# Moving the scattered writes of the inverted blocks from SyncE's queue to ScalarE's

## The edit

The eight scattered writes and their two waits leave `move_blocks`, which SyncE's queue runs between the weight loads. A new function, `scatter_rows`, holds them; ScalarE runs it at the event ("block", SUB + 8), which is ("block", 24). The semaphore `rv_out`, its count, the read of `rows_t` into `tc` (step 4, ahead of tile AQV + 11 = 25) and the rest stay.

```diff
--- before.py
+++ after.py
@@ -724,12 +724,6 @@
             elif step == 1:
                 sp.wait_ge(sem("blk_out"), 16 * 2 * NB)
                 sp.dma_start(blk_a[:], blocks_a).then_inc(sem("blk_in"), 16)
-            elif step < 4:
-
-                made, to, of = (("tv_made", rows_t, tv), ("rv_made", rows_r, blk_a))[step - 2]
-                sp.wait_ge(sem(made), 1)
-                for b in range(NB):
-                    sp.dma_start(to[b].rearrange("i n j -> n i j"), of[NUH * b:NUH * b + NUH].rearrange("n (i j) -> n i j", j=BLK)).then_inc(sem("rv_out"), 16)
             elif step == 4:
                 sp.wait_ge(sem("rv_out"), 16 * 2 * NB)
                 sp.dma_start(tc[:].rearrange("p n j -> p (n j)"), rows_t.rearrange("b i n j -> (b i) (n j)")).then_inc(sem("tc_in"), 16)
@@ -756,7 +750,7 @@
                     for g in range(3):
                         n = a[f"cw{g}"].shape[0]
                         sp.dma_start(o[f"win{g}"], a[f"cw{g}"][n - o[f"win{g}"].shape[0]:, :]).then_inc(sem("out_done"), 16)
-            steps_at = {AQV: (-1,), AQV + 2: (0, 1), AQV + 8: (2, 3), AQV + 11: (4,)}
+            steps_at = {AQV: (-1,), AQV + 2: (0, 1), AQV + 11: (4,)}
             for w in range(AK, Q0 + RAW):
                 for step in steps_at.get(w, ()):
                     move_blocks(sp, step)
@@ -1248,6 +1242,12 @@
                 act.wait_ge(sem("s_made"), u + 1)
                 act.dma_start(o["delta_s" if u == SMPU else "delta_p"], (state_s if u == SMPU else state)[:]).then_inc(sem("state_out"), 16)
 
+        def scatter_rows(act):
+            for made, to, of in (("tv_made", rows_t, tv), ("rv_made", rows_r, blk_a)):
+                act.wait_ge(sem(made), 1)
+                for b in range(NB):
+                    act.dma_start(to[b].rearrange("i n j -> n i j"), of[NUH * b:NUH * b + NUH].rearrange("n (i j) -> n i j", j=BLK)).then_inc(sem("rv_out"), 16)
+
         def program_scalar(act):
 
             act.wait_ge(sem("zeroed"), 1)
@@ -1324,6 +1324,8 @@
                     act.wait_ge(sem("a_made"), NU)
                     own_a.link(act, A.activation(cols["rk"][:], cols["ss"][:], ACT.Ln, bias=eps[:]))
                     A.activation(cols["rk"][:], cols["rk"][:], ACT.Exp, scale=-0.5).then_inc(sem("rk_made"), 1)
+                elif ev == ("block", SUB + 8):
+                    scatter_rows(act)
                 elif ev[0] == "conv":
                     scalar_conv(act, ev[1])
                 elif ev[0] == "silu":
```

## The program it belongs to

```python
def gated_delta_rule(q, k, v, log_a, beta, s0):
    ...
    kb = k * bt[..., None]
    a_mat = jnp.where(strict, jnp.einsum('nbhid,nbhjd->nbhij', kb, k) * decay, 0.0)
    eye = jnp.eye(C, dtype=f32)
    rhs = jnp.concatenate([kb * jnp.exp(G)[..., None], v * bt[..., None]], axis=-1)
    wu = lax.linalg.triangular_solve(eye + a_mat, rhs, left_side=True, lower=True)
    ...
    def step(S, xs):
        w_c, u_c, qk_c, qg_c, kd_c, gl_c = xs
        v_new = u_c - jnp.einsum('bhck,bhkv->bhcv', w_c, S)
        o_c = jnp.einsum('bhck,bhkv->bhcv', qg_c, S) + jnp.einsum('bhij,bhjv->bhiv', qk_c, v_new)
        S = S * gl_c[..., None, None] + jnp.einsum('bhck,bhcv->bhkv', kd_c, v_new)
        return S, o_c

def hybrid_layer(x, p0, win_past, conv_buf, s0, norm1, w_in, conv_w, a_log, dt_bias, gnorm_a,
                 w_br_a, w_br_b, w_out, norm2, w_up, w_down):
    ...
    h = rms_norm(x, norm1)
    proj = jnp.einsum('btd,de->bte', h, w_in)
    split_at = [int(i) for i in np.cumsum(IN_SPLITS)[:-1]]
    qkv_a, z, a_raw, b_raw, q_b, k_b, v_b, gate_a, gate_b = jnp.split(proj, split_at, axis=-1)
    ...
    merged = jax.nn.sigmoid(gate_a) * (o_a @ w_br_a) + jax.nn.sigmoid(gate_b) * (o_b @ w_br_b)
    x = x + merged @ w_out
    h2 = rms_norm(x, norm2)
    x = x + jnp.square(jax.nn.relu(h2 @ w_up)) @ w_down
    return x, new_win, s_new.astype(x.dtype), new_conv
```

## Where the time went without the edit

| what | value |
|---|---|
| time, median of 3 | 574.57 us (574.25 to 594.02) |
| profiled execution, its time | 571.11 us |
| its span on the slowest core (core 3) | 569.2 us |
| spans of the eight cores | 563.2 to 569.2 us |
| TensorE busy (matmul) | 528.5 us, 93% |
| VectorE / ScalarE / GpSimd busy | 272.9 / 196.8 / 67.0 us |
| DMA moved | 84.22 MB, mean 148 GB/s |
| SyncE's queue, longest wait for `tv` (line 732) | 31.8 us, once |

### Its profile

How to read it: one execution, slowest core, us unless ns; L and a number is a source line. 1 busy time by engine, 2 the same in 40 slices (tenths; PEclk the granted TensorE clock), 3 DMA queues, 4 the chain that set the end, 5 groups by cost and what they waited for, 6 DMA issues and landing times.

```text
span 569.2 us, 10404 instructions; the slowest of 8 cores (563.2 to 569.2 us)
## 1 busy us (share of the span) xinstructions
PE 528.5 (93%) x4377; PEld 494.3 (87%) x4377; DVE 272.9 (48%) x583; ACT 196.8 (35%) x445; POOL 67.0 (12%) x47
## 2 busy tenths in 40 slices
PE   1999999999999999778899999999999999999995
PEld 0679999999999989676688878789999999999995
DVE  2998467878788950056758574310241211110002
ACT  5823564565342131253553534325102211110001
POOL 0105123434530010121011100000000000000000
PEclk9999999999999999898999999986999999999999
DMA  8952037112235028489200013001899988887861
GB/s 199 315 116 64 12 60 203 38 37 57 73 98 183 1 35 218 155 170 274 99 19 14 25 39 111 20 20 50 251 319 342 326 291 290 287 287 275 290 210 40
DMA packets 41114, 84.22 MB, mean 148 GB/s; under 512 B 17804, under 2 KB 22460, under 8 KB 40892
## 3 DMA queue, kind: packets, MB, share of 16 engines
q1 hardware_dynamic: 38696, 80.85, 47.3%
q10 hardware_dynamic: 2372, 2.70, 1.9%
HBM read 80.01 MB, written 4.83 MB: 149 GB/s over the span
## 4 chain that ended last, share of the span: by engine, by line
PE 74%; DMA 9%; DVE 7%; ACT 4%; SPq 3%; issue 1%; POOL 1%; DVEq 0%; ACTq 0%; POOLq 0%
PE dense L882 27%; PE dense L875 20%; PE dense L865 6%; DMA wR<-in_wbig 6%; PE work L1097 3%; PE work L882 2%; DMA wR_late<-in_wbig 2%; PE dense L1081 2%; PE dense L1012 1%; PE work L901 1%; PE dense L1007 1%; PE dense L1001 1%; SPq L732 1%; DVE wL L816 1%; PE dense L1088 1%
## 5 line engine op out<-in xcount | busy, mean ns | idle before, releaser
L875 PE MATMUL dense<-hH,wH 128*128 128x342 f32 (+3 forms) x288 | 92.7, 322 | 1.8 <-POOL wL L812 1.5
L875 PE MATMUL dense<-hH,wL 128*128 128x342 f32 (+3 forms) x288 | 91.1, 316 | 0.0
L875 PE MATMUL dense<-hL,wH 128*128 128x342 f32 (+3 forms) x288 | 91.1, 316 | 0.0
L875 PEld LDWEIGHTS dense<-hH,wH 128*128 128x128 f32 x288 | 54.3, 188 | 3.3 <-issue 2.2
L875 PEld LDWEIGHTS dense<-hL,wH 128*128 128x128 f32 x288 | 54.2, 188 | 0.2
L875 PEld LDWEIGHTS dense<-hH,wL 128*128 128x128 f32 x288 | 54.2, 188 | 0.0
L812 POOL TENSOR_TENSOR wL<-wR,wH 128x1024 fp32r<-128x1024 f32 x14 | 33.7, 2405 | 133.3 <-ACT wH L808 133.3
L1646 DVE SCALAR_TENSOR_TENSOR cv<-raw,cw_sb,cv 128x1031 f32<-128x1031 f32 x24 | 41.8, 1743 | 15.0 <-ACT cv L1198 14.5
L865 PE MATMUL dense<-wH,hH 128*128 128x256 f32 (+1 forms) x144 | 41.3, 287 | 5.7 <-ACT qs L1176 4.1
L882 PE MATMUL dense<-hown,wR 128*128 128x132 f32 (+1 forms) x352 | 45.8, 291 | 0.7 <-DVE state_s L1505 0.4
L882 PEld LDWEIGHTS dense<-hown,wR 128*128 128x128 f32 x352 | 44.4, 203 | 2.0 <-issue 0.9
(11 more groups left out here) (294 smaller groups left out, 963.3 us busy)
## 6 DMA issues: line engine op xcount, KB each, us to landing
wR<-in_wbig SPq DMA_DIRECT2D x86, 512.0 KB, 5.1
wR_late<-in_wbig SPq DMA_DIRECT2D x36, 512.0 KB, 5.1
rows<-in_x SPq DMA_DIRECT2D x4, 684.0 KB, 15.0
growb<-grow_d ACTq DMA_DIRECT2D x1, 1536.0 KB, 11.5
wR_late<-in_wbr SPq DMA_DIRECT2D x4, 384.0 KB, 8.2
wR<-in_wbr SPq DMA_DIRECT2D x4, 384.0 KB, 10.0
rows<-in_x SPq DMA_DIRECT2D x2, 688.0 KB, 7.8
out_win<-in_cw SPq DMA_DIRECT2D x2, 512.0 KB
```

What stands on the lines that cost most here:

```text
L875: ins = PE.matmul(bank[0:m, 0:hi - lo], x, y[:, k, lo:hi], start=(k == 0 and t == 0), stop=(k == KD - 1 and t == len(terms) - 1))
```

## Measured

Change in run time: -0.51%.

| | before | changed |
|---|---|---|
| time, median of 6 runs each | 574.4 us | 570.59 us |
| ratio, 95% interval | | 0.9949 (0.993 to 0.9968) |
| profiled execution: its time | 571.11 us | 571.46 us |
| its slowest core and span | core 3, 569.2 us | core 1, 569.6 us |
| its spans, mean of eight cores | 566.7 us | 564.7 us |

What follows compares the result with a forecast made beforehand. The hand-over between weight loads and TensorE was taken as the bound. Idle time 2.9 us plus clock 2.4 us made 5.3, less 1 us for tile 25 and contention: 574.6 - 4.3 = 570.3 us, range 567.5 to 575.0.

Steps and rivals of the forecast that it cites:

- The main cause: SyncE's queue ahead of the last attention group: without the scatters, tiles 22 to 24 load some ten microseconds earlier.
- The idle time, 2.9 us: TensorE between 227 and 232 us: idle time falls from 4.15 to 1.2 us, as one group earlier, saving 2.9 us.
- The clock, 2.4 us: The 72 matmuls behind the gap: 7.8 us in place of 10.25, saving 2.4 us if the clock stays up.
- One us off for tile 25 and contention: Tile 25, still behind the scatters, lands in about 5 us in place of 9.71; 1 us deducted from the gain.
- That ScalarE could pay out of its idle time: ScalarE takes about 7 us of issues and later evictions of two query tiles, where it sat idle 12.89 us.
- That everything behind shifts with TensorE: Behind the last attention group all is a chain on TensorE, so the whole kernel gains the 4.3 us.
- The strongest way to the other side: Scatters sharing DMA engines with three tiles land about 6 us later; last group starts near 236 us, kernel about 578.5 us.

## Afterwards

### Why the prediction was right, and where its terms were off

It forecast 570.3 us, and 570.59 was measured. That the two lie so close is in part luck: the time saved by a faster clock was put 0.8 us too high, and the 1 us taken off for the last tile was 0.8 us too much, and the two cancel.

**The main cause.** SyncE loads the weights tile by tile and runs its list in order. It stood 31.8 us at the scattered writes, so tiles 22 to 24, the first three of the last attention group, were issued at 216.1 us although their slots were free by 207. That was the forecast, and it was right: with the change they are issued at 203.4 us. TensorE's idle time ahead of that group falls from 4.15 to 1.2 us on the core of the profile before, the clock stays at full speed behind it, and the group ends 3.8 us earlier in the mean of the eight cores; the kernel's time fell by as much, from 574.4 to 570.59 us. Leaving the scatters on SyncE and only moving them behind those three loads took 569.87 us (ratio 0.9902); moving them to ScalarE and holding the loads back took 577.05 us (1.0022). The gain is that of the earlier loads. The Trainium skill, DMA: Bandwidth & Descriptors, section "Issuing engines are not separate DMA queues", says that DMAs started by different engines run on the same 16 DMA engines, so that starting them on several engines saves only sequencer time. These two runs agree: the order on one queue brought the whole gain (0.9902), and the other queue without the earlier loads brought none (1.0022).

**The idle time, 2.9 us.** The forecast took it from the hand-over one group earlier, and on the core that it was read from it was met: between 227 and 232 us TensorE was busy 3.78 us in place of 0.85. What is left, 1.2 us, is the wait for the split of a weight tile into two parts, as one group earlier. Before, the wait ended with evictions on ScalarE, which freed TensorE's output bank at 231.59 us; they stood there behind the split that had waited for tile 25. VectorE's half of the split ended at 231.51 us, so the two waits ended nearly together. But that core had more to win than most. The wait was 2.8 to 4.6 us on the eight cores, 3.6 in the mean, and in the mean the group began 2.2 us earlier, counted from the first scatter.

**The clock, 2.4 us: mis-sized.** The granted clock behind the gap is 1.00 where it was 0.66, as forecast, but the 72 matmuls went from 10.25 to 8.67 us on that core (10.3 to 8.7 in the mean of eight), 1.6 us. The forecast priced the full clock at 46 matmuls in 5 us, the count of one stretch. The same matmuls one group earlier, 144 in 17.21 us, come at 41.8 in 5 us, and the 72 now at 41.5. A count of a stretch also holds the matmuls that reach over its edges: between 232 and 237 us the changed kernel counts 44 of these same matmuls. The low clock itself gave the better price: 0.66 over 5.00 us is a loss of 0.34 x 5.00 = 1.7 us. Slices of 1 us of the kernel before show where it lay (the same core; the clock is the third number from the end):

```profile
231.00:232.00 1.00, 0.35 (x3) 0.38 (x4) 0.50 (x1) 0.96 (x5) 0.00 (x0) 1.00 0.85 287
...
234.00:235.00 1.00, 1.00 (x6) 1.00 (x6) 0.00 (x0) 0.00 (x0) 0.00 (x0) 0.50 0.85 340
...
237.00:238.00 1.00, 1.00 (x11) 1.00 (x10) 0.00 (x0) 0.00 (x0) 0.00 (x0) 1.00 0.00 0
```

**One us off for tile 25 and contention: too much for the cause it named.** Tile 25, the last of the group, is loaded behind the read-back of the scattered writes. It was still issued only behind the scatters, at 218.5 to 222.1 us on the eight cores, and landed after 4.5 to 6.4 us, where the forecast had about 5. On the slowest core its split waited for it (222.07 to 228.51 us), and the group started 1.1 us later than it could; on the others it cost at most 0.3 us. In the mean of eight the group ended 0.2 us later than on the best core (28.6 and 28.4 us behind the first scatter). So on the core that the forecast was read from 2.9 + 1.6 us go, and with 0.2 off for tile 25 that makes 4.3 us, the same sum by other terms. In the mean it is 2.2 + 1.6 = 3.8 us: from the first scatter to the group's end that core had taken 32.95 us, the mean of the eight only 32.4.

**That ScalarE could pay out of its idle time** was right here, but with little to spare. Its issues took 7.2 to 8.7 us on the eight cores, where about 7 were forecast. On the core of the profile before two evictions came at 216.5 and 217.1 us in place of 204.3 and 205.5; TensorE lost at most 0.3 us to that on the slowest core. With tile 25 loaded ahead of the scatters too, the issues took 10.2 us on that core and TensorE stood 1.75 us for those evictions.

**That everything behind shifts with TensorE** held in the main. The group ends 3.8 us earlier in the mean, and over a second set of timed runs the cores end 3.2 us earlier. With tiles 30 and 31, which TensorE waits for next, issued earlier in both kernels it was 3.8 us.

**The strongest way to the other side**, scatters that land some 6 us late beside the tiles, exists: with the scatters on ScalarE and the loads held until the first four had landed, the last scatter took 10.07 us in place of 4.57, and the kernel was no faster than before. In the changed kernel the tiles are issued five microseconds ahead of the scatters, and the last scatter took 3.84 us on the slowest core.

### What to carry to other kernels

When a load stands in a queue behind something that waits, ask first whether the order can be changed; the same gain came from one entry in SyncE's list, without work for another engine. If it is another queue, check what the engine that lends it does behind those issues, and which transfers will now run at the same time. A gap on TensorE costs its length and the slower matmuls behind it, so price both, the second from the same matmuls at full clock or from the granted clock over the stretch. And compare means over cores and runs: two single profiles here differed by 2.0 us where the runs differed by 3.2.

### What the runs showed of the hardware

- Scatters of 128 KB that were issued together with 512 KB tiles landed at very different times by the queue that the tiles were on. In the kernel before, three tiles were issued on SyncE right behind the last scatter, and it landed after 4.57 us (4.1 to 5.2 on the eight cores). With the scatters on ScalarE and the tiles issued on SyncE at nearly the same moment it took 10.07 us (8.5 to 10.6). The Trainium skill, DMA: Bandwidth & Descriptors, section "Queues, rings and completion order", says that SP and ACT (SyncE and ScalarE) each own one row of rings on the same 16 DMA engines, and that an engine takes turns between the rows that have work, a packet at a time; by that, scatters on a row of their own share with the tiles. The trace agrees in the longer landing, 10.07 us against 4.57; the turns themselves no run shows.
- The issue of the eight scatters took longer with tiles moving. ScalarE needed 7.1 to 7.5 us on the eight cores in the kernel that held the loads back, so that no tile was issued ahead of them; it needed 7.2 to 8.7 with three tiles issued ahead and 8.0 to 10.2 with four. Behind four tiles one of the eight alone took 3.81 us on core 1.
- Two idle gaps, two clocks. On core 3 of the kernel before, behind 4.15 us of idle time, the granted clock fell from 1.00 to 0.50, from the upper of its two levels (2.4 GHz) to the lower (1.2 GHz), about 1 us after the matmuls had begun again. It stayed there from 233 to 236 us, while TensorE was busy throughout, and was 1.00 again from 237 to 240; over the stretch from 232 to 237 us the mean is 0.66. On the same core of the changed kernel, behind 1.2 us of idle time, it stayed at 1.00. The Trainium skill, TensorE: Matmul & The Clock Gate, Part 1, says that the throttled state is the default and that activity releases it; these rows agree, in that the clock fell behind the long gap and came back under steady matmuls.
